# A hybrid recurrent layer with 32 experts: the first two expert passes run on tokens routed before the last tile

## The edit

The first four passes now take experts 0 and 1, 2 and 3, 0 and 1, 2 and 3, in place of 0, 0, 2, 2. The early counts of the first four experts are raised to at least 64, so that tokens of the last tile fall only into passes 2 and 3 for them. The table of all earlier tokens is made by TensorE between the two halves of the last output projection, and the first two passes get their indices from it. Their gathers wait for the rows of the earlier tiles only; the rows in DRAM are laid out so that the last tile stands at the end. The last tile's choice, places and table are worked out between the parts of passes 0 and 1. These two passes keep their transposed tokens in the seventh weight buffer. Experts 5 and 6 are loaded as soon as the last router logits are there; the later ones wait for `mm1` of pass 1 and for the indices of passes 2 and 3. The preload has two semaphores in place of one, and the final sums wait for each of a token's two rows by itself.

```diff
-SEQUENCE = "HHLHLHLMLMMLL"
+SEQUENCE = "LHLHLMLMMLL"
...
+    for n in (0, 2, 0, 2):
+        rows((n, 64), (n + 1, 64))
+    rank_of += range(AT_ONCE)
+    ranks["H"] = AT_ONCE
...
+SOON = 2
...
+def preloaded(e):
+    return "preloaded" if e < 2 else "preloaded_b"
...
     (GpSimd, end of the trunk)
-        done(pool, "lg", NT - 1)
+        done(pool, "s_dn", NT - 1)
         for b in range(NX):
             ins = g.memset(X[b], 0.0)
...
-        pool.wait_ge(lasting["rows_stored"], 32)
+        pool.wait_ge(step("tail_stored"), 16 * (NT - 1))
+        pool.wait_ge(step("s_tail"), 32)
         for q in range(NX):
             pool.wait_ge(lasting["idx"], q + 1)
...
     (VectorE)
+            ts(e_total[:, 0:AT_ONCE], bank[4][:, 32:32 + AT_ONCE], float(2 * TS), None, ALU.max)
...
+        def early_table():
+            done(dve, "e_table_mm", 0)
+            whole_table(slice(0, SOON))
+            for q in range(SOON):
+                cp(idx[q][0], tokens[:, q:q + 1]).then_inc(lasting["idx"], 1)
...
         early_hot()
         residual(NT - 1, 0)
+        early_table()
         residual(NT - 1, 1)
...
         done(dve, "lg", NT - 1)
-        late_choice()
-        late_places()
-        late_table()
...
     (TensorE)
+        def early_table():
+            done(pe, "e_hot", 0)
             for (first, last), hot in zip(E_SLOTS, e_slot_hot):
                 for n in range(first, last):
...
+            ins.then_inc(step("e_table_mm"), 1)
...
         project_out(NT - 1, 0)
+        early_table()
         project_out(NT - 1, 1)
         turn_h2(NT - 1)
         route(NT - 1)
-        late_places()
...
     (SyncE, the experts)
-        for u in range(2):
-            reach(sp, f"xg_in{u}", 16)
-        for n in range(AT_ONCE, N_EXP):
+        sp.wait_ge(trunk_step("lg"), NT)
+        load_ranked(sp, AT_ONCE)
+        load_ranked(sp, AT_ONCE + 1)
+        reach(sp, "mm1", SOON)
+        sp.wait_ge(lasting["idx"], SOON + 2)
+        for n in range(AT_ONCE + 2, N_EXP):
             load_ranked(sp, n)
...
     (VectorE, the experts)
-        for q in range(NX, AHEAD):
-            indices(q)
-        put_xT(0)
-        put_xT(1)
-        for q in range(NQ):
+        late["choice"]()
+        late["places"]()
+        silu(0)
+        late["table"]()
+        indices(2)
+        indices(3)
+        put_hT(0)
+        out_rows(0)
+        silu(1)
+        out_rows(1)
+        outputs_stored(dve)
+        put_y(0)
+        put_hT(1)
+        put_xT(2)
+        indices(4)
+        put_xT(3)
+        v.memset(eps, EPS)
+        for q in range(SOON, NQ):
...
-            if q == 1:
+            if q == SOON + 1:
                 overflow_table()
-            if q == 2:
+            if q == SOON + 2:
                 gates()
...
     (TensorE, the experts)
         transposes(0)
+        mm1(0, 0, KC // 2)
+        late["positions_mm"]()
         transposes(1)
-        for q in range(NQ):
+        mm1(0, KC // 2, KC)
+        mm1(1, 0, KC // 2)
+        late["table_mm"]()
+        turn_h(0)
+        mm1(1, KC // 2, KC)
+        mm2(0)
+        turn_h(1)
+        transposes(2)
+        transposes(3)
+        for q in range(SOON, NQ):
             mm1(q)
-            if q:
-                mm2(q - 1)
+            mm2(q - 1)
             turn_h(q)
...
     (the final sums)
-            reach(dve, f"y2_in{t}", 32)
+            reach(dve, f"y2_in{t}_0", 16)
...
+            reach(dve, f"y2_in{t}_1", 16)
```

More of the change, by code:

```diff
@@ L66 @@
 EARLY = NTT - 1
+FIRST_ROW = [t * P for t in range(NT - 1)] + [(NT - 1) * P + NS, (NT - 1) * P]
+ROWS = [slice(FIRST_ROW[t], FIRST_ROW[t] + (P if t < NT else NS)) for t in range(NTT)]
+N_EARLY, N_ROWS = (NT - 1) * P + NS, NT * P + NS
 OVER_EARLY = (2 * ((NT - 1) * P + NS)) // (2 * TS + 1)
@@ L144, in shape_constants @@
     f.append((j % 64) == np.arange(64)[None, :])
-    row = np.repeat(2 * (t[:, None] + P * np.array(SLOT_TILE)[None, :]), 2, 1) + np.arange(2 * NTT)[None, :] % 2 - NONE
+    row = np.repeat(2 * (t[:, None] + np.array([FIRST_ROW[n] for n in SLOT_TILE])[None, :]), 2, 1) + np.arange(2 * NTT)[None, :] % 2 - NONE
     row[NS:, 2 * EARLY - 2:2 * EARLY] = 0
@@ L379, in build @@
             with nc.Block() as block:
-                step, kept = trunk(nc, stage, block, A, O, lambda a, b: arena[:, a:b], take, psum, bank, const, masks,
+                step, kept, late = trunk(nc, stage, block, A, O, lambda a, b: arena[:, a:b], take, psum, bank, const, masks,
                                    x2_d, h2_d, lg, rows_d, so_d, w13, w2, lasting, slots)
-                experts(nc, block, step, A, O, bank, const, masks_f, x2_d, h2_d, lg, y2_d, kept, w13, w2, lasting, slots)
+                experts(nc, block, step, late, A, O, bank, const, masks_f, x2_d, h2_d, lg, y2_d, kept, w13, w2, lasting, slots)
 def trunk(nc, ctx, block, A, O, arena_cols, take, psum, bank, const, masks, x2_d, h2_d, lg, rows_d, so_d, w13, w2, lasting, slots):
@@ L471, in trunk @@
     s_spare = take(544)
+    st2 = s_spare[:, 284:288]
     oT, h2T, sq2 = E[0], E[1], ce
@@ L514, in trunk @@
     l_uw_i, l_parts_i, l_addr_i, l_place_i = (ap.bitcast(I32) for ap in (l_uw_i, l_parts_i, l_addr_i, l_place_i))
-    places, table_f, l_any = xT_flat[0][:, 0:P], const[:, C_LV + 128:C_LV + 128 + TILES], masks[:, 831:832].bitcast(F32)
+    table_f, l_any = const[:, C_LV + 6 * P:C_LV + 6 * P + TILES], masks[:, 831:832].bitcast(F32)
     early_junk = within(z, la, 0, D)
@@ L546, in trunk @@
     once = {name: (group, names.index(name)) for group, names in ONCE.items() for name in names}
-    sems = {}
+    sems, late_part = {}, {}
     def step(name):
@@ L1220, in store_s @@
         def store_s():
-            rows = slice(NT * P, NT * P + NS)
+            rows = ROWS[NT]
             done(act, "s_h2", 0)
@@ L1696, in early_hot, with whole_table @@
             for (a, b), hot in zip(E_SLOTS, e_slot_hot):
-                tt(t3(hot, P), spread(iota, b - a, 1), spread(e_place[:, E2 + a:E2 + b], P), ALU.is_equal)
+                ins = tt(t3(hot, P), spread(iota, b - a, 1), spread(e_place[:, E2 + a:E2 + b], P), ALU.is_equal)
+            ins.then_inc(step("e_hot"), 1)
+        def whole_table(C):
+            then(ts(table_f[:, C], bank[5][:, C], float(NONE), None, ALU.add))
+            then(cp(table[:, C], table_f[:, C]))
+            then(ts(tokens[:, C], table[:, C], 1, None, ALU.logical_shift_right))
+        def early_table():
[3 more added lines that the diff above has]
+                cp(idx[q][0], tokens[:, q:q + 1]).then_inc(lasting["idx"], 1)
         LAST = slice(EARLY, NTT)
@@ L1709, in late_places @@
             done(dve, "l_pos_mm", 0)
-            then(tt(t3(l_tmp[:, 0:64], 32), t3(l_oh, 32), spread(bank[5][:, 0:32], 2, 1), ALU.mult))
+            then(tt(t3(l_tmp[:, 0:64], 32), t3(l_oh, 32), spread(bank[4][:, 0:32], 2, 1), ALU.mult))
             then(v.tensor_reduce(l_pos, t3(l_tmp[:, 0:64], 32), AX, ALU.add))
@@ L1720, in late_table @@
             tt(second, second, best, ALU.subtract)
-            done(dve, "l_places_mm", 0)
-            cp(places[0:TAB, :], bank[4][0:TAB, 0:P]).then_inc(step("l_places"), 1)
             done(dve, "l_late_mm", 0)
-            then(cp(l_any, bank[6][:, 0:1]))
+            cp(l_any, bank[4][:, 32:33])
             done(dve, "l_table_mm", 0)
[L1726 to L1731, removed]
+            whole_table(slice(SOON, TILES))
         def put_oT_s():
@@ L1824, in _ @@
         done(dve, "lg", NT - 1)
-        late_choice()
-        late_places()
-        late_table()
+        late_part.update(choice=late_choice, places=late_places, table=late_table)
     @block.tensor
@@ L2192, in early_tables, with late_positions, late_table @@
             mm(bank[5][0:1, P:P + 32], e_cols[F, 4:5], ident[F, F], start=True, stop=True).then_inc(step("e_tabs_mm"), 1)
-        def late_places():
-            mm(bank[5][:, 0:32], ones, e_total, start=True, stop=False, skip_group_check=True)
+        def early_table():
+            done(pe, "e_hot", 0)
             for (first, last), hot in zip(E_SLOTS, e_slot_hot):
                 for n in range(first, last):
-                    mm(bank[4][0:TAB, 0:P], e_tile_hot[:, TAB * n:TAB * n + TAB], hot[:, P * (n - first):P * (n - first) + P],
-                       start=(n == 0), stop=False, skip_group_check=True)
+                    ins = mm(bank[5][:, 0:TAB], hot[:, P * (n - first):P * (n - first) + P], e_tile_hot[:, TAB * n:TAB * n + TAB],
+                             start=(n == 0), stop=(n == E2 - 1), skip_group_check=True)
+            ins.then_inc(step("e_table_mm"), 1)
+        def late_positions():
             done(pe, "l_S", 0)
-            mm(bank[5][:, 0:32], cum, l_S, start=False, stop=True, skip_group_check=True).then_inc(step("l_pos_mm"), 1)
+            mm(bank[4][:, 0:32], ident, e_total, start=True, stop=False, skip_group_check=True)
+            mm(bank[4][:, 0:32], cum, l_S, start=False, stop=True, skip_group_check=True).then_inc(step("l_pos_mm"), 1)
```

(99 more changed lines are left out.)

56 lines of the change are left out of this document (26 added, 30 removed).

## The computation

```python
h = _rms_norm(x, norm1_g[li])
(g_q, g_k, g_v, g_a, g_g, d_qkv, d_a, d_b, d_g, h_q, h_f, h_i, h_g) = jnp.split(h @ w_in[li], offs, axis=-1)
o_a, sa = _gla_group(...)            # 6 heads, per-key decay
o_b, sb, buf = _deltanet_group(...)  # 6 heads, short convolution and delta rule
o_c, sc = _hgrn2_group(...)          # 4 heads
x = x + jnp.concatenate([o_a, o_b, o_c], axis=-1) @ w_out[li]
h2 = _rms_norm(x, norm2_g[li]).reshape(b * l, D_MODEL)
x = x + _hier_moe(h2, ...)
y = _rms_norm(x, final_norm_g)

# _hier_moe: the best of 4 groups, then the best 2 of its 8 experts, for every token
pg_top, g_idx = lax.top_k(softmax(x @ rg_w + rg_b), 1)
v2, i2 = lax.top_k(softmax(le_sel), 2)
h = silu(x @ w1[e]) * (x @ w3[e])    # w1, w3: 1024 x 256
h = h * gate
y = y + h @ w2[e]                    # w2: 256 x 1024
```

## The kernel as it stood

| what | value |
|---|---|
| time, median of 3 (lowest, highest) | 1392.25 us (1386.1, 1394.28) |
| the profiled execution: its own time, span | 1396.78 us, 1395.0 us |
| TensorE matmuls busy | 1257.4 us (90% of the span) |
| VectorE busy | 649.1 us (47%) |
| ScalarE busy | 395.2 us (28%) |
| GpSimd busy | 472.8 us (34%) |
| DMA | 317.29 MB, mean 227 GB/s |
| TensorE clock granted, mean | 0.936 |

### One profiled run, no edit

How to read it: one execution, slowest core, us unless ns; L and a number is a source line. 1 busy time by engine, 2 the same in 40 slices (tenths; PEclk the granted TensorE clock), 3 DMA queues, 4 the chain that set the end, 5 groups by cost and what they waited for, 6 DMA issues and landing times. The chain is left out here.

```text
span 1395.0 us, 32262 instructions
## 1 busy us (share of the span) xinstructions
PE 1257.4 (90%) x13708; PEld 958.4 (69%) x13708; DVE 649.1 (47%) x1464; ACT 395.2 (28%) x831; POOL 472.8 (34%) x398
## 2 busy tenths in 40 slices
PE   7988899989999999999999999978876999998950
PEld 6878689879978978987997887867763333333310
DVE  2848754355246336325624625457662522221228
ACT  2233134234224323423422432332200222221213
POOL 1615582272246238227414535524101111111100
PEclk9999999999999999999999999995787999999985
DMA  9886637834844862793584383365088889999967
GB/s 260 283 228 211 190 98 246 270 108 134 276 139 136 261 205 99 228 289 109 159 273 125 126 273 114 115 175 34 17 314 326 345 326 416 418 414 409 407 236 306
DMA packets 218296, 317.29 MB, mean 227 GB/s; under 512 B 15764, under 2 KB 188512, under 8 KB 209560
## 3 DMA queue, kind: packets, MB, share of 16 engines
q1 hardware_dynamic: 205256, 277.42, 59.4%
q10 hardware_dynamic: 6272, 20.88, 4.5%
q0 software_dynamic: 6624, 16.92, 3.1%
HBM read 295.46 MB, written 27.01 MB: 231 GB/s over the span
## 5 line engine op out<-in xcount | busy, mean ns | idle before, releaser
L1905 PE MATMUL psum<-arena 128*128 128x256 f32 (+3 forms) x1536 | 308.2, 353 | 4.0 <-issue 4.0
L1905 PEld LDWEIGHTS psum<-arena 128*128 128x128 f32 x1536 | 252.4, 192 | 33.3 <-issue 4.7
L2642 PE MATMUL psum<-arena 128*64 128x512 f32 (+1 forms) x832 | 167.4, 612 | 4.5 <-DMA arena<-in_exp_w 4.5
L1901 PE MATMUL psum<-arena 128*128 128x128 f32 x1152 | 141.2, 283 | 3.6 <-DVE arena L1315 3.6
L1901 PEld LDWEIGHTS psum<-arena 128*128 128x128 f32 x1152 | 136.8, 199 | 6.4 <-issue 5.8
L1473 DVE COPY_PREDICATED arena<-arena,psum 128x128 f32<-128x128 int32 x280 | 85.3, 304 | 114.1 <-PE psum L2094 107.1
L866 POOL TENSOR_TENSOR arena<-arena 128x768 f32<-128x768 f32 (+1 forms) x32 | 59.1, 1847 | 194.8 <-ACT arena L1105 194.8
L2642 PEld LDWEIGHTS psum<-arena 128*64 128x64 f32 (+1 forms) x832 | 51.2, 134 | 103.7 <-issue 101.4
L2229 PE MATMUL psum<-arena 128*128 128x256 f32 x512 | 116.7, 387 | 0.8 <-ACT arena L1188 0.8
L2229 PEld LDWEIGHTS psum<-arena 128*128 128x128 f32 x512 | 98.2, 195 | 14.6 <-ACT arena L1188 1.2
L2472 POOL DMA_INDIRECT y_d<-arena x23 | 23.0, 1002 | 213.5 <-DVE arena L2580 203.7
(11 more groups left out here) (427 smaller groups left out, 2049.6 us busy)
## 6 DMA issues: line engine op xcount, KB each, us to landing
arena<-in_w_in SPq DMA_DIRECT2D x96, 1024.0 KB, 6.1
arena<-in_exp_w SPq DMA_DIRECT2D x96, 1024.0 KB, 15.5
arena<-in_w_out SPq DMA_DIRECT2D x32, 1024.0 KB, 5.7
arena<-in_w_in SPq DMA_DIRECT2D x24, 512.0 KB, 5.7
arena<-y_d SPq DMA_DIRECT2D x16, 512.0 KB, 9.4
arena<-in_x_prompt ACTq DMA_DIRECT2D x15, 512.0 KB, 6.1
arena<-in_w_in SPq DMA_DIRECT2D x8, 576.0 KB, 4.4
arena<-in_w_in SPq DMA_DIRECT2D x8, 560.0 KB, 4.1
```

The costliest lines, as they stand in the source:

```text
L1901: ins = mm(b[:, j * P:(j + 1) * P], w[:, c, j * P:(j + 1) * P], hT[:, c, :], start=(c == 0), stop=(c == KC - 1))
L1905: ins = mm(b[:, 0:n], hT[:, c, :], w[:, c, 0:n], start=(c == 0), stop=(c == KC - 1))
L2642: ins = mm(bank[2 + q % 2][at:at + width, :].rearrange("p (m n) -> p m n", m=2), xT[q % 2][:, c, at:at + width], w13[n % NB][:, :, c, :], ...
```

## Forecast, written ahead of the run

The prediction took TensorE and the DMA engines, which carry the expert weights, as the bounds. The weights decide: 8.5 us, plus about 1 us at the end, summed as 1392 - 10 = 1382 us, range 1374 to 1390 us.

## On the chip

The kernel now needs 0.57% less time.

The changed kernel takes 1381.53 us (median of 20 runs, 1375.69 to 1391.52), the kernel before 1389.85 us in the same series (20 runs, 1383.47 to 1395.27). The ratio is 0.9943, with a 95% interval of 0.9925 to 0.9961: about 8 us faster, clear of noise.

What follows compares the result with a forecast made beforehand.

Steps and rivals of the forecast that it cites:

- The router is delayed by the early table: At the output projection: the early table's 5.39 us of matmuls join the router's path; it ends about 5 us later.
- Pass 2 starts 11 us sooner: Third expert pass: its gather lands near 1072 us, so it starts near 1076 us instead of 1086.95, 11 us sooner.
- From pass 0 on TensorE rests only once, and DMA runs almost full: Kernel before, expert passes: TensorE rests only 4.51 us, at 1259.27 us; DMA almost full after 9 us at 91 GB/s.
- The weights decide the later passes: Weight queue restarts near 1116 us instead of 1124.64, 8.5 us sooner; the wait at 1259.27 us grows to about 7.
- Asking for experts 5 and 6 early fills the hole: Their weights, asked for before the 9 us DMA gap at 1053 us, fill it; no separate gain was given.
- About 1 us at the end: Final sums: they no longer wait for both rows of a tile, which saves about 1 us.
- The strongest way to the other side: Delayed router and late table behind pass 0's work: pass 2 at 1092 us, 1397 us in all; over 1% slower: 0.04.

## Afterwards

### Why the prediction was right

It forecast 1382 us, between 1374 and 1390, and the kernel takes 1381.53 us. That the two agree to 0.5 us is luck. The forecast took 10 us off a base of 1392.25 us (the median of three runs); the base is 1389.85 us by 20 runs, and the gain is 8.3 us. The two errors, 2.4 and 1.7 us, cancel.

The main cause of the measured 8 us: the first two expert passes fill the time in which TensorE waited for the last tile's routing, so that the third one, pass 2 (passes are counted from 0), starts 11.3 us sooner. All such times are counted from the last tile's transposes, ahead of what the change moves. What the traces of the two kernels make of the 11.3 us:

- 1.8 us are lost at once: TensorE has idled for the gathered rows of passes 2 and 3 (1.88 and 1.63 us), its granted clock is 0.80 over the first product of pass 2, and that takes 8.84 us in place of 7.09.
- 1.6 us come on top in these two traces: behind a wait of 2.04 us for VectorE that both kernels have, the kernel before ran the next transposes and product slowly (1.87 and 7.88 us, where the changed kernel took 1.05 and 7.09). The stretch is not steady: both traces of the kernel before and its variant have it, and two of the five of the changed kernel and its variants.
- 4.0 us are given back to the stream of expert weights: TensorE waits for it for 8.4 us in place of 4.5, and the product behind each kernel's longest wait is slow as well, so that the whole price is 10.6 us in place of 6.7.
- 1.2 us are gained in the final sums.

Together 11.3 - 1.8 + 1.6 - 4.0 + 1.2 = 8.3 us. With the stream made lighter in both kernels (half of `w2` not loaded for 25 experts), every later wait for weights vanished, and the distance between the two, from the transposes to the end, grew from 8.3 to 10.3 us in the traces (by medians of few runs 13.2 us: 1382.76 and 1369.58 us). So the weights do take part of the gain. There pass 2 was 11.3 us sooner as well, its own first product took 2.1 us longer, and the slow stretch stood in both.

- **The router is delayed by the early table: right, but the term was too large.** The forecast took the 5.39 us that the table's 32 matmuls had taken and said about 5 us. They take 3.71 us in the new place, and the router starts 3.5 us later. The change also swaps the two operands of these matmuls, so that each has 96 columns in place of 128; that this alone makes them shorter was not tried.
- **Pass 2 starts 11 us sooner: right, 11.3 us measured.** The steps held too: the preload was to end near 1056 us, the late table to be there near 1062, pass 2's gather to land near 1072. With 3.1 us added, by which the old trace runs later ahead of the change, TensorE takes up pass 1's weights at 1057.0, the table's products end (1058.36 on its own clock) at 1061.5, and TensorE takes up the gathered rows at 1070.9. What the forecast did not see is why the table is that late. TensorE makes it behind the first half of pass 1, which waits 1.65 us for the last preloaded weights. With the table's matmuls put ahead of that half, pass 2 started 3.3 us sooner, and everything behind it as well, to 1377.57 us. The gather of pass 3, which the forecast left out, is on the path too, since TensorE transposes passes 2 and 3 before it multiplies pass 2: it is taken up at 1073.7 on that clock. And the forecast counted a start 11 us sooner as 11 us of TensorE's time, though pass 2 itself became 1.8 us longer.
- **From pass 0 on TensorE rests only once, and DMA runs almost full: both misread.** The kernel before also waits 2.79 us and 2.04 us for VectorE, at 1074 and 1099.5 us, and its DMA engines moved 224 GB/s from 1089 to 1101 us and 47 GB/s from 1119 to 1125 us. The sum has no term from either reading.
- **The weights decide the later passes: right, but the 8.5 us rest on a restart that came elsewhere.** The forecast gave 8.5 us sooner for pass 16, and 7.2 us were measured. The wait there was to grow from 4.5 to about 7 us; it is 8.4 us in two pieces, and a product behind it is 2.3 us slower. So the term was 1.3 us too favourable. It was taken from one request, the tenth expert's `w2`, which was to go out 8.5 us sooner and went out 13.3 us sooner. The last full stop of the changed kernel stands earlier: the eighth expert's `w2` waits for the end of pass 2's second product (`mm2`), at 1096.56 us in the new trace, 2.1 us later than before if both are counted from the transposes; by then the ninth expert and half of the tenth have yet to be asked for as well. What the stream gains is the balance of its holes: by the bytes moved, it is 3.4 MB or 8 us ahead 140 us past the transposes. So it is in part luck that 8.5 stands near 7.2. With the first passes in the order of before (the last tile's tokens of experts 1 and 2 left out), so that these experts' buffers come free one pass sooner, the wait shrank to 3.4 us and the kernel took 1376.98 us; by the trace 4.6 us of that are the stream's, more than the 4.0 us given back. It is the interleaved order of the first four passes that gives them back.
- **Asking for experts 5 and 6 early fills the hole: true, but no gain was seen.** The forecast said that it fills the gap, and did not say that it gains. DMA moved 420 GB/s from 1053 to 1062 us where it had moved 91. Yet with that request put back by 20 us the kernel took 1383.95 us, a ratio to the kernel before of 0.9946 for 0.9943, and the last expert product started at the same time within 0.1 us: the idle time only moves, from behind the request to ahead of it.
- **About 1 us at the end: right.** From the last expert product to the end it was 52.1 us before and is 50.9 us now. In the two kernels with lighter weights it is 52.1 and 51.0 us. That the split wait of the sums does it was not tried by itself.
- **The strongest way to the other side, a late table so late that pass 2 starts at 1092 us, did not come.** VectorE's SwiGLU for pass 0 did stand ahead of the late table, but it ended at 1055.0 us, and on the table's path TensorE's half pass was later than that.

The Trainium skill bears on the limit. "Perfetto Trace Analysis", section "Roofline", says that a single active core on trn2 is bounded by its 16 DMA engines, at about 435 GB/s together. The trace agrees: in the 130 us from 1110 us on the share is 1.02 at 418 GB/s, and no window of 9 us or more that is shown here has over 420 GB/s.

### What to carry to other kernels

Filling an engine's wait is worth that wait only until the next limit, so find the event that restarts the other stream, here the pass whose end gives a weight buffer back. Requests issued sooner ahead of a full stop in their own queue gained nothing here (1383.95 us with two experts asked for late, 1381.53 us early, the same within noise), while what moved that event moved the end: 3.3 us with the table's matmuls ahead, about 4.6 us with the buffers free one pass sooner. When small pieces are woven into an in-order engine, keep those that others wait for ahead of those that wait for a transfer. Where the part ahead of a change varies by more than the change brings (10 us here), line the traces up at the last event that the change can't touch.

### What the hardware showed that was not expected

A wait of TensorE can cost more than its length. The changed kernel around pass 16, windows in the columns of above:

```profile
1243.00:1249.00 6.00, 0.02 (x4) 0.05 (x5) 0.63 (x2) 0.47 (x1) 2.03 (x2) 0.81 1.02 418
1249.00:1254.00 5.00, 5.00 (x28) 1.43 (x32) 0.00 (x0) 0.00 (x0) 0.00 (x0) 0.54 1.03 416
1254.00:1258.50 4.50, 4.50 (x46) 1.27 (x36) 0.11 (x1) 0.00 (x0) 0.00 (x0) 1.00 1.02 417
```

After 6.14 us of idleness the granted clock is 0.54 over the next 5 us, that is close to 1.2 GHz, and then 1.0 again, 2.4 GHz. The same 64 matmuls take 9.35 us in place of 7.07 without the wait, so the wait costs 6.14 + 2.28 = 8.4 us in all (the two waits of 2.22 and 6.14 us happen to add up to 8.4 as well). This accounts for the surplus of the kernels with lighter weights: counted to the start of the last expert product, in the changed kernel 2.22 + 6.14 + 2.28 = 10.6 us were to be had, less the 1.6 us that a slower stretch at passes 4 and 5 took with the light weights, and 9.2 us came; in the kernel before 4.51 + 2.16 = 6.7 us, and 7.1 came.

The Trainium skill, page "TensorE: Matmul & The Clock Gate", section "HAM oscillation — how this bites in real kernels", describes the same thing: TensorE waits for a DMA, its clock falls, and the next tile starts slow. The trace agrees, with 0.54 for the granted clock and 2.28 us for the price here. Not each wait has it. Both kernels wait 2.04 us for VectorE in an early pass; the clock behind it, in the kernel before and then in the changed one:

```profile
1099.50:1103.00 3.50, 3.48 (x14) 2.28 (x16) 2.14 (x8) 0.60 (x1) 1.00 (x1) 0.55 1.03 425
```

```profile
1110.20:1114.00 3.80, 3.73 (x22) 2.06 (x24) 2.58 (x11) 0.60 (x1) 1.00 (x1) 1.00 1.01 424
```

The next eight transposes take 1.87 us in the first and 1.05 us in the second. With light weights both kernels have the slow form (1.90 and 1.85 us). So when one trace of each kernel is compared, up to 1.6 us of the difference can come from this alone; the sum above names it.
